# A two-layer attention and expert block: selection rounds, transposes, bias loads, weight splitting and gated outputs rearranged

## The chip, the core and the metric

The kernel runs on one core of a Trainium2 chip. Times are microseconds (us) on the device, from the profile of one execution or from repeated runs. The engines of the core are TensorE (PE: matmuls and transposes, with PEld for its weight loads), VectorE (DVE), ScalarE (ACT), GpSimd (POOL) and SyncE (SP, which issues DMAs here). Each runs its own queue in order and waits on semaphores. Lower is better.

## The reference, cut to what matters

Two layers, 512 tokens of width 1024, float32. Each layer mixes the tokens with three attention branches and then sends each token to two of 16 experts.

```python
for l in range(DEPTH):                                   # DEPTH = 2
    h = rms_norm(x, norm_mix_g[l])
    x = x + hybrid_mixer(h, ...)                         # three branches, gated
    h = rms_norm(x, norm_ffn_g[l])
    x = x + hier_moe(h, ...)                             # 16 experts, 2 a token

def hybrid_mixer(h, ...):
    aq, ak, av, bq, bk, bv, cq, ck, cv, iq, ik, iw = jnp.split(h @ w_in, split_points, axis=-1)
    oa = diff_attention(...)          # A: 4 heads, p = p1 - lambda * p2, all earlier chunks
    ob = sliding_sink_attention(...)  # B: 8 heads, a band of 3 chunks, a sink term
    oc = dsa_attention(...)           # C: 8 heads, the 128 best keys of each query
    y = jnp.einsum('bsnw,nwd->bsnd', jnp.stack([oa, ob, oc], axis=2), w_branch)
    gates = jax.nn.sigmoid(h @ w_gate + b_gate).reshape(bsz, seq, N_BRANCH, D_MODEL)
    return jnp.sum(gates * y, axis=2) @ w_out

# every branch adds a bias that depends on the distance of key and query:
s = jnp.einsum('bqhd,bqkd->bqhk', qb, k_sel) + bias_tab[t5_bucket(sel - q_pos)]
# C chooses its keys:
score = jnp.einsum('bqhk,bqh->bqk', jax.nn.relu(logits), wib)
_, sel = lax.top_k(score, top_k)      # top_k = 128
```

## The kernel before

Each layer goes through five stages. First the tokens are normalised and turned. Then `h @ w_in` is computed in seven column chunks (`P_CHUNKS`: index columns, A's queries and keys, B's queries, keys and values, C's queries, A's values). Then come 51 attention slots; then the output projection; then routing and experts.

Weights arrive in units of 256 rows by up to 512 columns in `raw` (three slots, issued by SyncE). GpSimd splits each unit into a high part `w_hi` (L671) and a low part `w_lo` (L675, two instructions of 128x512), and TensorE multiplies with three matmuls for each product (L770 to L772). GpSimd starts a unit when TensorE is through with the unit before last.

The attention has 48 jobs of a query tile of 128 each: four tiles for each of 4 A heads, 4 B pairs and 4 C pairs of heads. Slot s holds, on TensorE, the transposes of job s-2 (L949), the scores of job s (L938), the values of job s-3 (L960, L970), and then five or six groups of three dense matmuls of the gates and branch outputs. `turns` says whether the transposes of a job go through one or two fills of the bank T[0]; with two, the second stands behind the third dense group of the slot. VectorE in slot s does `soft` of job s (bias and score added, maximum: L1631, for C with its mask first, L1626), then `post` of job s-1 (L1644 or L1648, which norms the probabilities), then the rest: A's output rows (L1658 to L1672), low parts (L1685), branch outputs (L1696 to L1702). ScalarE in slot s copies the turned probabilities of job s-2 (L1301 or L1305), takes the exponentials of job s-1 (L1292), reads finished outputs and takes the tanh of the gates (L1344). The scores of job s wait for `soft` of job s-1; the transposes of job s wait for its `post`.

Branch C's choice of 128 keys takes 16 rounds of MAX8 and MATCH_REPLACE8 (L1591, L1592) for each of three tile rows, of 256, 384 and 512 columns, and a closing mask operation (L1595). `ROUNDS_AT` says how many rounds stand behind which projection chunk, 42 in all; the last six stand one each at the end of the slots 1 to 6.

The bias tiles are read from a staircase in DRAM by DMAs that SyncE issues (L542), two for a head: at the last projection chunk for the first two heads, later between the weight units, behind waits for `soft_done`.

A branch output (`branch_out`) is gated in place: `(tanh + 1) * y` is written to the bank G (L1698), the earlier branches are added (L1700, or L1702 for the last branch), and for the last branch ScalarE and VectorE split the sum into `hT_hi` (L1348) and `hT_lo` (L1706), from the bank.

The parts that the change touches, with the profile's line numbers:

## Time and profile before

| | |
|---|---|
| median of three runs | 1513.67 us (1513.46 to 1513.74) |
| the profiled execution | 1513.46 us, span 1511.7 us |
| mean granted TensorE clock | 0.983 of 2.4 GHz |
| busy: TensorE matmuls | 1428.4 us, 94% |
| VectorE | 708.3 us, 47% |
| GpSimd | 615.2 us, 41% |
| ScalarE | 440.4 us, 29% |
| first layer: projections, attention, output | 42 to 198, 198 to 478, 478 to 530 us |
| first layer: routing and experts | 530 to 745 us |
| second layer | the same stages 739.4 us later |

A busy TensorE is one whose matmuls overlap, so 94% is not the share of its peak. What counts is where it stands still. In the rows below a bracket such as `[2.67 <-PE bank L938]` is the idle time of the engine ahead of this instruction, and what ended it. `x2` at the end of a timeline row means that two instructions are merged in it.

### The profile page before, as it was taken

To read this page: it belongs to the slowest core of one execution; us is meant where nothing else is said; L and a number is where in the kernel's file an instruction comes from. 1 tells how busy PE (TensorE), PEld (TensorE's weight loads), DVE (VectorE), ACT (ScalarE), POOL (GpSimd) and SP (SyncE) were. 2 spreads that over 40 slices of the span, in tenths; PEclk is the share of its full clock that TensorE was granted. 3 is DMA by queue.
4 is the path that set the end of the run, shared out by engine and by line. 5 is a ranking of instruction groups with operands and counts; after the bars stand their busy time and mean duration, and the time that the engine had idled before them with its cause. 6 is when DMAs were issued, how large, how long until landed. Compare 5 with 4: busy or idle time off the path is not lost.

```text
span 1511.7 us, 18839 instructions
## 1 busy us (share of the span) xinstructions
PE 1428.4 (94%) x6658; PEld 998.7 (66%) x6658; DVE 708.3 (47%) x1881; ACT 440.4 (29%) x1126; POOL 615.2 (41%) x523
## 2 busy tenths in 40 slices
PE   4999999999999989999779999999999999899995
PEld 3778877777777865544366887777777777554442
DVE  3276865646674142212145677654557444222211
ACT  3323233333432131112143322333343313112111
POOL 2656654544345511222155565544443463122221
PEclk9999999999999999999979999999999999999998
DMA  4435322223212846999742242222222147399993
GB/s 146 142 96 149 106 65 79 67 76 93 86 57 71 297 159 209 297 331 325 210 134 70 57 124 84 74 63 74 88 83 74 64 147 288 114 320 307 321 313 101
DMA packets 148560, 225.27 MB, mean 149 GB/s; under 512 B 18480, under 2 KB 95722, under 8 KB 148458
## 3 DMA queue, kind: packets, MB, share of 16 engines
q1 hardware_dynamic: 136264, 198.58, 40.4%
q0 software_dynamic: 9648, 16.81, 4.7%
q10 hardware_dynamic: 2546, 8.57, 1.4%
q8 instruction: 57, 0.93, 0.2%
q14 instruction: 45, 0.37, 0.1%
HBM read 216.51 MB, written 31.25 MB: 164 GB/s over the span
## 4 chain that ended last, share of the span: by engine, by line
PE 86%; DVE 7%; issue 2%; ACT 2%; POOL 1%; DMA 1%; SPq 1%; POOLq 0%; DVEq 0%; ACTq 0%
PE bank L770 16%; PE bank L772 15%; PE bank L771 15%; PE bank L1023 15%; PE bank L1045 7%; PE bank L938 4%; PE bank L949 3%; PE bank L970 2%; PE bank L1009 2%; PE bank L960 1%; PE bank L893 1%; POOL w_lo L675 1%; DVE probs L1631 1%; DVE mixed L1471 1%; PE bank L906 1%
## 5 line engine op out<-in xcount | busy, mean ns | idle before, releaser
L675 POOL TENSOR_TENSOR w_lo<-raw,w_hi 128x512 fp32r<-128x512 f32 (+2 forms) x288 | 360.1, 1272 | 12.0
L671 POOL TENSOR_SCALAR w_hi<-raw 128x1024 fp32r<-128x1024 f32 (+2 forms) x144 | 151.8, 1054 | 460.2 <-PE bank L772 456.0
L1023 PE MATMUL bank<-work,ptmp 128*128 128x512 f32 x512 | 226.8, 596 | 1.9 <-ACT ptmp L1355 1.7
L770 PE MATMUL bank<-w_lo,hT_hi 128*128 128x512 f32 (+2 forms) x576 | 216.6, 376 | 4.6 <-POOL w_lo L675 4.6
L771 PE MATMUL bank<-w_hi,hT_lo 128*128 128x512 f32 (+2 forms) x576 | 212.3, 369 | 0.0
L772 PE MATMUL bank<-w_hi,hT_hi 128*128 128x512 f32 (+2 forms) x576 | 212.2, 368 | 0.0
L1023 PEld LDWEIGHTS bank<-work,ptmp 128*128 128x128 f32 x512 | 95.4, 191 | 110.9 <-issue 108.8
L770 PE MATMUL bank<-hT_lo,w_hi 128*128 128x512 f32 x384 | 159.2, 415 | 0.0
L772 PE MATMUL bank<-hT_hi,w_hi 128*128 128x512 f32 x384 | 150.7, 393 | 0.0
L771 PE MATMUL bank<-hT_hi,w_lo 128*128 128x512 f32 x384 | 150.0, 391 | 0.0
L770 PEld LDWEIGHTS bank<-w_lo,hT_hi 128*128 128x128 f32 x576 | 109.1, 189 | 29.0 <-issue 6.5
L772 PEld LDWEIGHTS bank<-w_hi,hT_hi 128*128 128x128 f32 x576 | 109.1, 189 | 18.0
L771 PEld LDWEIGHTS bank<-w_hi,hT_lo 128*128 128x128 f32 x576 | 109.2, 190 | 16.3
L1045 PE MATMUL bank<-work,pT 128*128 128x512 f32 x256 | 115.4, 593 | 1.9 <-DVE pT L1924 1.9
L712 POOL DMA_INDIRECT probs<-normed_dram,slot_token x32 | 33.3, 1041 | 202.0 <-PE bank L1009 174.4
L1908 DVE TENSOR_TENSOR sq<-sq,bank 128x256 f32<-128x256 f32 x32 | 13.4, 420 | 171.1 <-ACT sq L1432 171.1
L1432 ACT ACTIVATE sq<-bank 128x256 f32<-128x256 f32 x32 | 12.3, 385 | 262.2 <-PE bank L1023 262.2
L770 PEld LDWEIGHTS bank<-hT_lo,w_hi 128*128 128x128 f32 x384 | 72.2, 188 | 20.6 <-issue 8.3
L772 PEld LDWEIGHTS bank<-hT_hi,w_hi 128*128 128x128 f32 x384 | 72.1, 188 | 16.2
L771 PEld LDWEIGHTS bank<-hT_hi,w_lo 128*128 128x128 f32 x384 | 72.4, 188 | 12.4
L770 PE MATMUL bank<-oT_lo,w_hi 128*128 128x512 f32 x192 | 79.6, 414 | 0.5 <-DVE hT_lo L1706 0.5
L1045 PEld LDWEIGHTS bank<-work,pT 128*128 128x128 f32 x256 | 46.1, 190 | 48.3 <-issue 45.9
(288 smaller groups left out, 2183.3 us busy)
## 6 DMA issues: line engine op xcount, KB each, us to landing
work<-in_w_ff_gate SPq DMA_DIRECT2D x66, 512.0 KB, 6.9
work<-in_w_ff_up SPq DMA_DIRECT2D x66, 512.0 KB, 8.7
work<-in_w_ff_down SPq DMA_DIRECT2D x33, 1024.0 KB, 5.1
raw<-in_w_gate SPq DMA_DIRECT2D x48, 512.0 KB, 3.8
raw<-in_w_in SPq DMA_DIRECT2D x40, 512.0 KB, 3.6
raw<-in_w_branch SPq DMA_DIRECT2D x24, 512.0 KB, 3.7
raw<-in_w_out SPq DMA_DIRECT2D x16, 512.0 KB, 3.7
normed_dram<-mixed ACTq DMA_DIRECT2D x8, 512.0 KB, 2.6
```

The source lines that it names most:

```text
L671: nc.gpsimd.tensor_scalar(w_hi[:, two, :, 0:w], raw[:, slot, :, 0:w], 1.0, 0.0, ALU.mult, ALU.add).then_inc(split_hi, 1)
L675: last = nc.gpsimd.tensor_tensor(w_lo[:, two, kk, 0:w], raw[:, slot, kk, 0:w], w_hi[:, two, kk, 0:w].bitcast(F32), ALU.subtract)
L712: nc.gpsimd.indirect_dma_start(out=gather_rows[:, e % 2, :], out_offset=None, in_=xn_dram, in_offset=bass.IndirectOffsetOnAxis(ap=rows, ax ...
L770: nc.tensor.matmul(out_ap, s_hi, m_lo, start=start, stop=False)
L771: nc.tensor.matmul(out_ap, s_lo, m_hi, start=False, stop=False)
L772: return nc.tensor.matmul(out_ap, s_hi, m_hi, start=False, stop=stop)
L938: last = nc.tensor.matmul(S[m][:, 0:job.nk], q[r, job.u, job.i * P:(job.i + 1) * P], k[r, keys], start=True, stop=True)
L949: last = nc.tensor.transpose(T[0][:, col:col + P], prob_bufs[job.g % 3][:, mm, b * P:(b + 1) * P], ident[:, :])
L970: last = nc.tensor.matmul(O[HD * m:HD * (m + 1), job.i * P:(job.i + 1) * P], v, p[:, m, b * P:(b + 1) * P], start=(b == 0), stop=(b == len ...
L1009: last = nc.tensor.transpose(S[a][:, q * P:(q + 1) * P], gather_rows[:, e % 2, dt * P:(dt + 1) * P], ident[:, :])
L1023: last = nc.tensor.matmul(G[e % 2][:, :], et[:, e % 2, kt * P:(kt + 1) * P], work[:, n % RING, kk, :], start=(kt == 0), stop=(kt == KT - 1))
L1045: last = nc.tensor.matmul(G[2 + c][:, :], pT[:, e % 2, f * P:(f + 1) * P], w[:, f, c * 512:(c + 1) * 512], start=(f == 0), stop=(f == 1))
```

## The change

Five edits, none of which changes the arithmetic. The last six selection rounds go from the slots 1 to 6 to the last projection chunk. `turns` becomes 2 for all B and C jobs. The bias loads go from SyncE's queue to ScalarE's: four issues at chunk 5, two for a later A head, four for each pair, ahead of the exponentials of the first job of a head or pair. GpSimd's two subtractions of a unit become one of 1,024 columns. The gated branch is written over the gate in SBUF instead of the bank; with it the adds of the second and third branch, ScalarE's high part and VectorE's low part of the sum read from SBUF.

```diff
--- before.py
+++ after.py
@@ -40,7 +40,7 @@
 POW_AFTER = (5, 7, 10, 13)
-ROUNDS_AT = {1: 8, 2: 10, 3: 2, 4: 12, 5: 10}
+ROUNDS_AT = {1: 8, 2: 10, 3: 2, 4: 12, 5: 10, 6: 6}
 DENSE_ORDER = [("gate", 0, 0), ("gate", 0, 1), ("gate", 1, 0), ("gate", 1, 1), ("y", 0, 0), ("y", 0, 1),
                ("gate", 2, 0), ("y", 1, 0), ("y", 1, 1), ("gate", 2, 1), ("y", 2, 0), ("y", 2, 1)]
@@ -86,7 +86,7 @@
             self.tiles = list(range(self.i + 1))
         self.k0, self.nk = P * self.tiles[0], P * len(self.tiles)
         self.c0 = SEQ - self.nk
-        self.turns = 2 if self.name == "C" and 2 * self.nk > 512 else 1
+        self.turns = 1 if self.name == "A" else 2
 N_JOBS = (A_HEADS + (B_HEADS + C_HEADS) // 2) * TT
@@ -528,41 +524,6 @@
-            def bias_rows(l, gh, dst, done):
...
-            def bias_before(l, n):
-                if n == unit_at[("in", len(P_CHUNKS) - 1, 0)]:
-                    for h in range(2):
-                        bias_rows(l, h, bias[:, h, :], bias_in[h])
-                for u in range(1, A_HEADS - 1):
-                    if n == unit_behind(TT * u):
-                        sp.wait_ge(soft_done, TT * u)
-                        bias_rows(l, u + 1, bias[:, (u + 1) % 2, :], bias_in[(u + 1) % 2])
-                if n == unit_behind(A_JOBS - 2 * TT):
-                    sp.wait_ge(pair_set, 1)
-                    load_pair(l, 0)
-                for q in range((B_HEADS + C_HEADS) // 2 - 1):
-                    if n == unit_behind(A_JOBS + TT * q):
-                        sp.wait_ge(soft_done, A_JOBS + TT * q)
-                        load_pair(l, q + 1)
@@ -575,7 +536,6 @@
                     if l and n == unit_at[("out", 0, 0)]:
                         for s in late_sems:
                             sp.sem_clear(s)
-                    bias_before(l, n)
                     sp.dma_start(raw[:, n % RAW_SLOTS, :, 0:w],
                                  unit_source(units[n], l)).then_inc(raw_in[n % RAW_SLOTS], 16)
                     h = n - RAW_SLOTS
@@ -671,10 +631,8 @@
                 nc.gpsimd.tensor_scalar(w_hi[:, two, :, 0:w], raw[:, slot, :, 0:w], 1.0, 0.0,
                                         ALU.mult, ALU.add).then_inc(split_hi, 1)
                 pool.wait_ge(split_hi, n + 1)
-                for kk in range(UNIT_KT):
-                    last = nc.gpsimd.tensor_tensor(w_lo[:, two, kk, 0:w], raw[:, slot, kk, 0:w],
-                                                   w_hi[:, two, kk, 0:w].bitcast(F32), ALU.subtract)
-                last.then_inc(split_done, 1)
+                nc.gpsimd.tensor_tensor(w_lo[:, two, :, 0:w], raw[:, slot, :, 0:w],
+                                        w_hi[:, two, :, 0:w].bitcast(F32), ALU.subtract).then_inc(split_done, 1)
             pool.wait_ge(pre_half, 2)
             for l in range(DEPTH):
@@ -943,11 +901,9 @@
                 if m == 0:
                     pe.wait_ge(p_ready, job.g + 1)
                 pe.wait_ge(t_free, turn_fill[job.g, m])
-                for mm in range(2) if job.turns == 1 and job.pair is not None else (m,):
-                    for b in range(len(job.tiles)):
-                        col = (mm - m) * job.nk + b * P
-                        last = nc.tensor.transpose(T[0][:, col:col + P],
-                                                   prob_bufs[job.g % 3][:, mm, b * P:(b + 1) * P], ident[:, :])
+                for b in range(len(job.tiles)):
+                    last = nc.tensor.transpose(T[0][:, b * P:(b + 1) * P],
+                                               prob_bufs[job.g % 3][:, m, b * P:(b + 1) * P], ident[:, :])
                 last.then_inc(t_done, 1)
             def times_values(job):
@@ -1283,9 +1239,37 @@
                     act.wait_ge(relu_used, n - 3)
                 nc.scalar.activation(probs[:, n % 4, 0:nk], S[n % 2][:, 0:nk], ACT.Relu).then_inc(relu_done, 1)
+            def bias_rows(gh, dst, done):
+                if l == 0:
+                    act.wait_ge(stair_in, 16 * (gh + 1))
+                for half in range(2):
+                    c0 = bias_start(gh)
+                    c1 = SEQ - CHUNK if half == 0 else SEQ
+                    if half == 1 and c0:
+                        c0 += CHUNK
+                    r0 = CHUNK * half
+                    rows = stair[gh, 0:P * SPAN].rearrange("(p n) -> p n", n=SPAN)
+                    act.dma_start(dst[r0:r0 + CHUNK, c0:c1],
+                                  rows[r0:r0 + CHUNK, P - 1 + c0:P - 1 + c1]).then_inc(done, 16)
+            def load_bias(h):
+                bias_rows(h, bias[:, h % 2, :], bias_in[h % 2])
+            def load_pair(q):
+                for m in range(2):
+                    bias_rows(A_HEADS + 2 * q + m, pair_bias[q % 2][:, m, :], pair_in[q % 2])
             def exps(job):
                 g = job.g
                 act.wait_ge(soft_done, g + 1)
+                if job.name == "A" and job.i == 0 and 1 <= job.u < A_HEADS - 1:
+                    load_bias(job.u + 1)
+                if g == A_JOBS - 2 * TT:
+                    act.wait_ge(pair_set, 1)
+                    load_pair(0)
+                if job.pair is not None and job.i == 0 and job.pair < (B_HEADS + C_HEADS) // 2 - 1:
+                    load_pair(job.pair + 1)
                 w = job.nk + 1 if job.name == "B" else job.nk
                 for m in range(2):
                     p = prob_bufs[g % 3][:, m, 0:w]
@@ -1297,11 +1281,6 @@
                 act.wait_ge(t_done, turn_fill[job.g, m] + 1)
                 if job.g >= 2:
                     act.wait_ge(pv_done, job.g - 1)
-                if job.turns == 1 and job.pair is not None:
-                    nc.scalar.activation(pT_bufs[job.g % 2][:, 0:2, 0:job.nk],
-                                         T[0][:, 0:2 * job.nk].rearrange("p (m n) -> p m n", m=2),
-                                         ACT.Copy).then_inc(t_free, 1)
-                    return
                 nc.scalar.activation(pT_bufs[job.g % 2][:, m, 0:job.nk], T[0][:, 0:job.nk], ACT.Copy).then_inc(t_free, 1)
             def pair_hi(q, src):
@@ -1345,7 +1324,7 @@
                                                  bias=pcol[:, row:row + 1]).then_inc(g_free, 1)
                 for dt in range(KT):
                     act.wait_ge(y2_sum, dt + 1)
-                    nc.scalar.activation(hT_hi[:, dt, :], G[dt % 4][:, :], ACT.Copy, scale=0.5).then_inc(y2_hi, 1)
+                    nc.scalar.activation(hT_hi[:, dt, :], gates[2][dt], ACT.Copy, scale=0.5).then_inc(y2_hi, 1)
             def et_out(e):
                 act.wait_ge(et_turned, 2 * e + 1)
@@ -1393,6 +1372,9 @@
                 for c in range(len(P_CHUNKS)):
                     if c >= 1:
                         turned_out(c - 1)
+                    if c == 5:
+                        load_bias(0)
+                        load_bias(1)
                     for n in range(4 if c == 1 else 0):
                         index_relu(n)
                     chunk_out(c)
@@ -1692,18 +1673,19 @@
                 v.wait_ge(g_done, 4 * k + t + 1)
                 v.wait_ge(g_free, 4 * dense_chunk("gate", n, c) + t + 1)
                 gate = gates[n][dt]
+                gated = nc.vector.scalar_tensor_tensor(gate, gate, 1.0, G[t][:, :], ALU.add, ALU.mult)
                 if n == 0:
-                    nc.vector.scalar_tensor_tensor(gate, gate, 1.0, G[t][:, :], ALU.add, ALU.mult).then_inc(g_free, 1)
+                    gated.then_inc(g_free, 1)
                     return
-                link(nc.vector.scalar_tensor_tensor(G[t][:, :], gate, 1.0, G[t][:, :], ALU.add, ALU.mult))
+                link(gated)
                 if n == 1:
-                    nc.vector.tensor_tensor(gates[0][dt], gates[0][dt], G[t][:, :], ALU.add).then_inc(g_free, 1)
+                    nc.vector.tensor_tensor(gates[0][dt], gates[0][dt], gate, ALU.add).then_inc(g_free, 1)
                 else:
-                    nc.vector.tensor_tensor(G[t][:, :], gates[0][dt], G[t][:, :], ALU.add).then_inc(y2_sum, 1)
+                    nc.vector.tensor_tensor(gate, gates[0][dt], gate, ALU.add).then_inc(y2_sum, 1)
             def mixed_lo(dt):
                 v.wait_ge(y2_hi, dt + 1)
-                nc.vector.scalar_tensor_tensor(hT_lo[:, dt, :], G[dt % 4][:, :], 0.5, hT_hi[:, dt, :].bitcast(F32),
+                nc.vector.scalar_tensor_tensor(hT_lo[:, dt, :], gates[2][dt], 0.5, hT_hi[:, dt, :].bitcast(F32),
                                                ALU.mult, ALU.subtract).then_inc(g_free, 1)
             def attention():
@@ -1729,8 +1711,6 @@
                     for kind, n, c, _, t, _, _, last_of_bank, _ in groups_of(s):
                         if kind == "y" and last_of_bank:
                             branch_out(n, c, t)
-                    if 1 <= s <= len(rounds) - rounds_done:
-                        top_round(*rounds[rounds_done + s - 1])
                 for c in range(2):
                     for t in range(4):
                         branch_out(2, c, t)
```

Three places show how rows move on the queues. First, VectorE at the end of the projections of the first layer. `ISA probs,job_neg<-bias,bank` is the softmax step (`soft`) of the first jobs, with the accumulator read behind each; MAX and MATCH_REPLACE are a round. Before:

```order
L1591 MAX top<-score 128x8
L1592 MATCH_REPLACE score<-top,score 128x512
L1631 ISA probs,job_neg<-bias,bank 128x128
L1631 ISA job_neg 128x1
L1631 ISA probs,job_neg<-bias,bank 128x128
L1631 ISA job_neg 128x1
...
L1640 RECIPROCAL job_inv<-job_sum 128x2
L1642 TENSOR_SCALAR job_mix<-job_sum,job_inv,neg_lam 128x1
L1644 SCALAR_TENSOR_TENSOR probs<-probs,job_mix 128x128
L1591 MAX top<-score 128x8
L1592 MATCH_REPLACE score<-top,score 128x512
```

After:

```order
L1573 MAX top<-score 128x8
L1574 MATCH_REPLACE score<-top,score 128x512
L1573 MAX top<-score 128x8
L1574 MATCH_REPLACE score<-top,score 128x512
L1577 TENSOR_SCALAR score<-score 128x512
L1612 ISA probs,job_neg<-bias,bank 128x128
L1612 ISA job_neg 128x1
L1612 ISA probs,job_neg<-bias,bank 128x128
```

The first softmax step of the attention stood ahead of the six rounds and now stands behind them and behind the closing mask operation on `score`.

Second, ScalarE around the exponentials of job 8 (the first tile of the third A head, 128 columns). Before:

```order
L1305 ACTIVATE pT<-bank 128x384
L1292 ACTIVATE probs,job_sum<-probs,job_neg 128x512 x2
L1335 ACTIVATE oT_hi<-bank,sub_gain 128x512
L1305 ACTIVATE ptmp<-bank 128x512
L1292 ACTIVATE ptmp,job_sum<-ptmp,job_neg 128x128 x2
L1305 ACTIVATE pT<-bank 128x128
```

After:

```order
L1314 ACTIVATE oT_hi<-bank,sub_gain 128x512
L1284 ACTIVATE ptmp<-bank 128x512
L1253 DMA bias<-staircase_dram 64x448
L1253 DMA bias<-staircase_dram 64x512
L1253 DMA sq<-staircase_dram 64x192 x4
L1276 ACTIVATE ptmp,job_sum<-ptmp,job_neg 128x128 x2
L1284 ACTIVATE pT<-bank 128x128
```

Six DMA issues stand between the copy of job 7's turned probabilities and the exponentials of job 8. Pairs of heads have four in that place.

Third, VectorE in the last branch. Before:

```order
L1698 SCALAR_TENSOR_TENSOR bank<-work,bank 128x512
L1702 TENSOR_TENSOR bank<-X,bank 128x512
L1698 SCALAR_TENSOR_TENSOR bank<-work,bank 128x512
L1702 TENSOR_TENSOR bank<-X,bank 128x512
L1706 SCALAR_TENSOR_TENSOR hT_lo<-bank,hT_hi 128x512
```

After:

```order
L1676 SCALAR_TENSOR_TENSOR work<-work,bank 128x512
L1684 TENSOR_TENSOR work<-X,work 128x512
L1676 SCALAR_TENSOR_TENSOR work<-work,bank 128x512
L1684 TENSOR_TENSOR work<-X,work 128x512
L1688 SCALAR_TENSOR_TENSOR hT_lo<-work,hT_hi 128x512
```

The order is the same; the rows now write and read `work` in SBUF where they wrote and read the bank.

## Rows read from the trace of the kernel before

**Rows 1.** The page, part 1: busy us, share of the span, instructions.

```profile
PE 1428.4 (94%) x6658; PEld 998.7 (66%) x6658; DVE 708.3 (47%) x1881; ACT 440.4 (29%) x1126; POOL 615.2 (41%) x523
```

**Rows 2.** Timeline of TensorE: start, us, engine, line, operation, out<-in, count, idle.

```profile
229.65 0.55 PE L949 MATMUL bank<-ident,probs 128*128 128x128 f32 x3 [0.99 <-DVE probs L1644]
...
429.08 0.44 PE L949 MATMUL bank<-ident,probs 128*128 128x128 f32 x2 [0.78 <-DVE probs L1648]
```

**Rows 3.** Timeline of VectorE, the selection rounds.

```profile
185.55 0.69 DVE L1591 MAX8 top<-score 128x8 f32<-128x512 f32 x1
186.36 0.68 DVE L1592 MATCH_REPLACE8 score<-top,score 128x512 f32<-128x512 f32 x1
...
226.61 0.43 DVE L1595 TENSOR_SCALAR score<-score 128x512 f32<-128x512 f32 x1
```

**Rows 4.** Timelines of VectorE and TensorE at the first jobs' scores.

```profile
189.70 0.29 DVE L1631 CUSTOM_DVE_ANT_0 probs<-bias,bank 128x128 f32<-128x128 f32 x1 [2.67 <-PE bank L938]
...
193.07 0.70 PE L938 MATMUL bank<-work 64*128 64x256 f32 x4
```

**Rows 5.** Timelines of SyncE's queue and of ScalarE, before the last chunks.

```profile
146.01 2.41 SPq L542 DMA_DIRECT2D bias<-staircase_dram  x4
...
160.79 0.60 ACT L1242 ACTIVATE mixed<-bank 128x512 f32<-128x512 f32 x1 [0.54 <-PE bank L772]
```

**Rows 6.** Timeline of TensorE; stretches with busy us and granted clock (PEclk).

```profile
566.65 0.60 PE L1032 MATMUL bank<-ident,sq 128*128 128x128 f32 x2 [2.73 <-DVE sq L1908]
...
566.79:570.20 3.41, 3.36 (x6) 1.45 (x7) 0.84 (x2) 0.00 (x0) 0.00 (x0) 0.50 0.53 184
...
1305.21 0.44 PE L1032 MATMUL bank<-ident,sq 128*128 128x128 f32 x2 [2.73 <-DVE sq L1908]
...
1305.20:1309.00 3.80, 3.58 (x10) 1.70 (x11) 0.92 (x2) 0.00 (x0) 0.00 (x0) 1.00 0.41 138
```

**Rows 7.** Timeline of TensorE, a B slot, then a C slot.

```profile
303.61 0.50 PE L770 MATMUL bank<-hT_lo,w_hi 128*128 128x512 f32 x1
...
307.16 0.38 PE L949 MATMUL bank<-ident,ptmp 128*128 128x128 f32 x2
...
430.56 0.50 PE L770 MATMUL bank<-hT_lo,w_hi 128*128 128x512 f32 x1
...
432.74 0.49 PE L949 MATMUL bank<-ident,probs 128*128 128x128 f32 x3
...
434.46 0.38 PE L949 MATMUL bank<-ident,probs 128*128 128x128 f32 x2
```

**Rows 8.** Timelines of VectorE and TensorE at job 8.

```profile
238.10 0.35 DVE L1644 SCALAR_TENSOR_TENSOR ptmp<-ptmp,job_mix 128x128 f32<-128x128 f32 x1
...
240.89 0.27 PE L949 MATMUL bank<-ident,ptmp 128*128 128x128 f32 x1
```

**Rows 9.** Timeline of GpSimd, units of 256 and of 512 columns.

```profile
119.25 1.42 POOL L675 TENSOR_TENSOR w_lo<-raw,w_hi 128x256 fp32r<-128x256 f32 x2
...
469.49 2.55 POOL L675 TENSOR_TENSOR w_lo<-raw,w_hi 128x512 fp32r<-128x512 f32 x2
```

**Rows 10.** Waits of TensorE: us in total, times, longest.

```profile
PE bank L770 <- POOL w_lo L675: 4.6, 4, 1.6
```

**Rows 11.** Timelines of VectorE and GpSimd where both want their operands.

```profile
408.01 2.68 DVE L1648 TENSOR_SCALAR probs<-probs,job_inv 128x512 f32<-128x512 f32 x2
...
427.20 1.82 DVE L1648 TENSOR_SCALAR probs<-probs,job_inv 128x384 f32<-128x384 f32 x2
...
427.53 2.63 POOL L675 TENSOR_TENSOR w_lo<-raw,w_hi 128x512 fp32r<-128x512 f32 x2
```

**Rows 12.** Timelines of VectorE and GpSimd in the last branch.

```profile
470.36 0.69 DVE L1702 TENSOR_TENSOR bank<-X,bank 128x512 f32<-128x512 f32 x1
...
474.29 0.68 DVE L1706 SCALAR_TENSOR_TENSOR hT_lo<-bank,hT_hi 128x512 fp32r<-128x512 f32 x1
...
473.96 1.06 POOL L671 TENSOR_SCALAR w_hi<-raw 128x1024 fp32r<-128x1024 f32 x1 [1.92 <-PE bank L772]
```

More of the change, by code:

```diff
@@ L171, in groups_of @@
         return dense[in_slots * s // SLOTS:in_slots * (s + 1) // SLOTS]
-    def unit_behind(s):
-        return unit_at[groups_of(s)[0][0:4]] + UNITS_K
     ctx = ExitStack()
@@ L1597, in _ @@
             rounds = [(i, r) for i in range(1, TT) for r in range(TOP_K // 8)]
-            rounds_done = sum(ROUNDS_AT.values())
             def soft(job):
```

14 lines of the change are left out of this document (removed).

## The prediction

> **What bounds the kernel now.** I read the busy shares first. TensorE's matmuls are busy 94% of the span [rows 1], so a gain must come from its few gaps, and any new wait ahead of it is paid in full. Next I read TensorE's timeline in the attention stretch, 198 to 478 us in the first layer, where all five edits act (the second layer repeats it 739.4 us later). Its slots are regular: transposes of job s-2, scores of job s, values of job s-3, then 15 or 18 dense matmuls. It stands still where VectorE is late: before 229.65 for 0.99 us and before 429.08 for 0.78 us [rows 2]. Third, VectorE's timeline: how much room it has before TensorE needs it. Last, ScalarE's and GpSimd's, for what the moved DMA issues and the merged subtraction meet. The profiled execution took 1513.46 us (span 1511.7), the median is 1513.67; I add to the first and the two agree within 0.02%, so I keep its figure.
>
> **1. Six selection rounds move in front of attention.** At present ten rounds of the 512-wide row end at 187.04 (186.36 + 0.68). A round takes 1.51 us: the last one runs from 185.55 to 187.04 and a hand-over of 0.03 follows [rows 3]. Then VectorE idles 2.67 us and starts the first softmax step at 189.70; it ends about 190.2. The second job's scores start on TensorE at 193.07 and may not start before that step is done [rows 4]. With six more rounds (9.1 us) and the closing mask operation (0.43, the row at 226.61) in front, VectorE is free at 187.04 + 9.1 + 0.5 = 196.6.
>
> The four bias DMAs that now stand on ScalarE's queue ahead of the last query chunk's copies push VectorE back too. SyncE took 2.41 us to issue these four [rows 5]. ScalarE had 0.54 us idle before that chunk's first copy at 160.79; it catches up part of the other 1.9 because it waited between copies. I take 1.0 (bounds 0 and 1.9). The first softmax step so ends at 196.6 + 1.0 + 0.5 = 198.1, and TensorE, ready at 193.07, waits **5.0 us** a layer (4.0 to 6.0). Nothing hides it: all dense work of the slot stands behind the scores on the same queue. Two layers: +10.0.
>
> What goes is the 0.99 us wait before 229.65: it comes from the sixth job slot, where a round and the mask stood ahead of softmax. Without them (1.9 us) that step is early enough, and ScalarE's exponentials are next. -1.0 a layer, -2.0.
>
> **2. The clock after that stop.** In the first layer a stop of 2.73 us before 566.65 is followed by 3.41 us at a granted clock of 0.50, the 1.2 GHz level; in the second layer the same stop before 1305.21 is followed by 1.00, which is 2.4 GHz [rows 6]. A stop of 5.0 us is nearly twice as long, so I expect the fall. At half speed 3.41 us do 1.7 us less work: +1.7 a layer, +3.4 (bounds 0 and 3.4). The Trainium skill ("TensorE: Matmul & The Clock Gate", Part 1) says that idleness returns the engine to 1.2 GHz and sustained work releases it; the trace agrees in one of its two equal cases.
>
> **3. Transposes of a pair split in two turns.** 16 jobs of branch B and 8 of C change in a layer. The trace has both forms. One turn: dense work starts at 303.61 and the next slot at 307.16, 3.55 us for 15 matmuls. Two turns: from 430.56 to 434.46 it is 3.90 with three transposes inside [rows 7]. At the slot's head a transpose costs 0.11 (0.49 for three against 0.38 for two), so these three would have cost 0.33 there; 3.90 - 3.55 - 0.33 = 0.02. For 48 jobs +1.2 (bounds 0 and 5). ScalarE's extra copy waits for mid-slot; what stands behind it (a tanh of a gate, the copy of the output bank) is wanted by TensorE a slot later.
>
> **4. Bias loads on ScalarE.** 36 DMA issues of a layer now stand ahead of the exponentials of a head's or pair's first job, 0.60 each by the SyncE row. SyncE's queue loses them, and no row shows TensorE waiting for it, so nothing comes back. Job 8 gets six, 3.6 us: its last normalising step now ends at 238.10 + 0.35 = 238.45 and TensorE takes it at 240.89 [rows 8], 2.44 of room, so +1.1 a layer, +2.2. The seven jobs that get four issues lose 2.4 us, which is about the room that job 8 has, and I put them at zero. If an issue on ScalarE cost 0.35 the whole term would be zero (six of them are under 2.44); at 0.8 it is +2.4 for job 8 and 0.8 for each of the seven, 16 in two layers.
>
> **5. One GpSimd subtraction instead of two.** The two of a 512-wide unit take 2.55, the two of a 256-wide unit 1.42 [rows 9]: 1.13 for 512 columns more, so a start costs about 0.15 and the merged one takes 2.4. TensorE waits for GpSimd at four places, 4.6 us in all [rows 10]; that gives about -0.1 each, -0.5 in all.
>
> Against it stands what VectorE does meanwhile. Two normalisations of 384 columns start at 427.20. The second meets the subtraction that began at 427.53 and the pair takes 1.82; TensorE's wait before 429.08 follows. At 408.01 two of 512 columns take 2.68 [rows 11]. So a VectorE step that comes while GpSimd holds the operands waits for that instruction's end, which is now 2.4 us after its start and not 1.27. Both places have under 0.1 us of room: +1.05 and +1.1 a layer, **+4.3** (bounds 0 and 8; most other meetings have over a microsecond of room, or are with the second half, where nothing changes). The Trainium skill says it as a rule ("SBUF — State Buffer", on the shared port pair): whichever of the two starts first holds the pair for its whole instruction, and the other fully blocks. These rows agree.
>
> **6. The gated branches go to SBUF.** At the last branch, VectorE's add (L1702) and low part (L1706) now read one operand from PSUM and take 0.69 and 0.68, though GpSimd subtracts from 469.49 to 472.04 [rows 9, 12]. After the change both operands are in SBUF, and they are exposed like the rows of part 5. Walked through [rows 12]: the add of 470.36 waits until the merged subtraction ends at 471.9, ends at 472.4; next add and low part run to 474.3; GpSimd's w_hi of 473.96 follows until 475.4 and holds the third add to 475.9; GpSimd, already waiting, subtracts until 478.3; and the low part of 474.29 ends at 478.85 instead of 474.97. TensorE's last branch needs it at 475.1 for its second bank. From then on the low parts keep ahead, so TensorE loses **3.8 us** a layer, +7.6 (bounds 0, if VectorE always starts first, and 9). The second half of these steps has over 5 us until the output projection needs it. The Trainium skill ("VectorE: DVE Perf Modes", the TRN2 errata) gives 58 fixed cycles for an SBUF source and 120 for PSUM, by which each of these would gain 65 ns and the tail half a microsecond; this trace has 0.69 us with a PSUM operand, and shows no such gain to count on.
>
> **Sum.** 10.0 - 2.0 + 3.4 + 1.2 + 2.2 - 0.5 + 4.3 + 7.6 = +26.2, so 1539.7 us.
>
> **Rivals.**
> - The holds hurt little: parts 5 and 6 depend on which engine starts first within tenths, and every earlier shift moves that. Without 4.3 and with 0.5 for the tail: +14.8, 1528.3. For it: many meetings with room now. Against it: GpSimd's starts are tied to TensorE's progress, as VectorE's are, so the meetings should recur. 0.22.
> - The clock holds after the stop: +22.8, 1536.3. For it the second layer's row. 0.10.
> - The DMA issues push normalisations into the merged subtraction, as with a job whose step would then begin just behind its start: up to 2.3 and 1.1 us at two places a layer, +6.8, 1546.5. 0.15.
> - Faster: the stop at the second scores doesn't come, because VectorE gets through sixteen rounds early. Then only the gain at 229.65, the shorter subtraction and the 1.2 of part 3 remain, with holds that hide: -1.3, 1512.2. It needs the rounds to end before 192.6, four microseconds sooner than 1.51 us each allow. 0.03.
> - No change, if such losses and gains cancel: 0.03.
>
> The forecast has 0.47. The range from 1523 to 1549 takes in the bounds of parts 1, 5 and 6 and the first three rivals. A change within 0.2% (3 us) is what this kernel's measurements can't tell from none: faster 0.03, same 0.03, slower 0.94.
>
> **What would show it.** Right: a gap of about 5 us on TensorE before the second job's scores, released by the first softmax step, then 3.4 us at 0.50; no gap at the seventh job's transposes; ScalarE's DMA issues about 0.6 each; normalisations that last until a GpSimd instruction of 2.4 us ends; a wait of 3 to 4 us in the last branch. Wrong: softmax of the first job starting before 192.6, adds of 0.69 beside a running subtraction, or gaps at each split job's second turn.

## The result, and the profile after

The changed kernel takes 1551.46 us (median of four runs, 1549.14 to 1557.81) against 1513.70 before: a ratio of 1.0251, 95% interval 1.0219 to 1.0285, or 37.8 us slower. The forecast was 1539.7 with a range up to 1549. The sign and most places were right; the size was too small, by 11.8 us against the median and 10.1 against the profiled execution. That execution took 1549.75 us, 36.3 more than the profiled one of before, and this difference can be followed place by place.

The page's busy shares, as in [rows 1]:

```profile
PE 1442.6 (93%) x6658; PEld 1002.9 (65%) x6658; DVE 749.6 (48%) x1881; ACT 449.0 (29%) x1174; POOL 596.2 (39%) x379
```

VectorE is busy 41.3 us longer with the same 1881 instructions. It does no more work: its instructions last longer. The sixteen low parts of the last branch (L1706, now L1688) alone take 1609 ns each instead of 685; the rows below show what holds them. TensorE's 14.2 us more of "busy" for the same 6658 matmuls are mostly the clock: the stretches at a granted clock of 0.50 add up to 73 us instead of 53. Who waits for whom says it in one view (TensorE's waits: us in total, times, longest):

```profile
PE bank L896 <- DVE job_neg L1612: 9.1, 2, 4.5
PE bank L905 <- DVE probs L1629: 8.4, 7, 1.7
PE bank L728 <- DVE hT_lo L1688: 6.6, 5, 2.5
...
PE bank L905 <- DVE ptmp L1625: 3.6, 2, 1.8
...
PE bank L728 <- POOL w_lo L634: 1.1, 2, 0.5
PE bank L851 <- POOL w_lo L634: 1.0, 2, 0.5
```

The first row is the stop at the second job's scores, 4.5 us a layer. The normalisations of pairs (L1629) cost 8.4 us and the low parts of the last branch (L1688) 6.6. The wait for GpSimd's low parts, 4.6 us in [rows 10], has shrunk to 2.1. In time, TensorE's stops of 0.7 us and more in the first layer's attention, and one of the second:

```profile
196.76 1.23 PE L896 MATMUL bank<-work 64*128 64x256 f32 x4 [4.54 <-DVE job_neg L1612]
...
246.92 0.33 PE L905 MATMUL bank<-ident,ptmp 128*128 128x128 f32 x1 [1.81 <-DVE ptmp L1625]
...
403.05 0.33 PE L905 MATMUL bank<-ident,probs 128*128 128x128 f32 x1 [0.79 <-DVE probs L1629]
...
421.63 0.66 PE L905 MATMUL bank<-ident,probs 128*128 128x128 f32 x4 [0.94 <-DVE probs L1629]
...
440.85 0.55 PE L905 MATMUL bank<-ident,probs 128*128 128x128 f32 x3 [1.64 <-DVE probs L1629]
...
487.95 0.47 PE L728 MATMUL bank<-oT_lo,w_hi 128*128 128x512 f32 x1 [0.72 <-DVE hT_lo L1688]
...
492.07 0.50 PE L728 MATMUL bank<-oT_lo,w_hi 128*128 128x512 f32 x1 [2.48 <-DVE hT_lo L1688]
...
1114.93 0.33 PE L905 MATMUL bank<-ident,probs 128*128 128x128 f32 x1 [1.68 <-DVE probs L1629]
```

Of these only the one before 440.85 has an ancestor in [rows 2], the 0.78 before 429.08; the 0.99 before 229.65 is gone. What holds VectorE at 440 us and in the last branch (timelines of VectorE and GpSimd):

```profile
437.94 2.86 DVE L1629 TENSOR_SCALAR probs<-probs,job_inv 128x384 f32<-128x384 f32 x2
438.19 2.38 POOL L634 TENSOR_TENSOR w_lo<-raw,w_hi 128x1024 fp32r<-128x1024 f32 x1
...
483.79 2.08 DVE L1684 TENSOR_TENSOR work<-X,work 128x512 f32<-128x512 f32 x1
482.92 2.40 POOL L634 TENSOR_TENSOR w_lo<-raw,w_hi 128x1024 fp32r<-128x1024 f32 x1
...
489.18 2.83 DVE L1688 SCALAR_TENSOR_TENSOR hT_lo<-work,hT_hi 128x512 fp32r<-128x512 f32 x1
488.80 2.66 POOL L634 TENSOR_TENSOR w_lo<-raw,w_hi 128x1024 fp32r<-128x1024 f32 x1
```

In each pair VectorE's step ends 0.2 to 0.6 us behind the end of the subtraction that it met: the pair of normalisations takes 2.86 instead of the 1.82 of [rows 11], the add 2.08 and the low part 2.83 instead of the 0.69 and 0.68 of [rows 12].

And the granted clock behind five stops, then behind two equal ones where nothing happens (stretch, busy us of each engine, granted clock in the third column from the end):

```profile
196.60:200.00 3.40, 3.23 (x9) 2.20 (x10) 1.58 (x9) 0.88 (x4) 0.00 (x0) 0.53 0.03 7
247.75:251.10 3.35, 3.35 (x15) 2.87 (x12) 2.74 (x13) 0.80 (x4) 0.00 (x0) 0.54 0.52 157
442.30:445.60 3.30, 3.30 (x10) 2.58 (x9) 1.28 (x7) 1.03 (x4) 0.00 (x0) 0.54 0.37 134
951.46:957.60 6.14, 6.14 (x16) 4.42 (x17) 1.47 (x7) 0.86 (x4) 0.61 (x1) 0.50 0.00 1
1247.90:1251.20 3.30, 3.30 (x10) 2.15 (x8) 1.64 (x3) 0.64 (x1) 0.00 (x0) 0.53 0.42 155
1003.10:1006.50 3.40, 3.40 (x19) 2.50 (x20) 2.20 (x9) 1.26 (x5) 0.00 (x0) 1.00 0.48 154
492.10:495.50 3.40, 3.14 (x13) 2.25 (x14) 2.50 (x4) 0.63 (x1) 0.00 (x0) 1.00 0.41 154
```

Subtracting the start times of the same matmul in both traces (at the second scores 196.76 - 193.07) gives how late TensorE is at each place, and the steps between places are the prices:

| place | layer 1 | layer 2 | both | forecast |
|---|---|---|---|---|
| projections, before attention | -0.9 | -0.8 | -1.7 | -0.5 |
| stop at the second scores | 4.6 | 4.6 | 9.2 | 10.0 |
| clock behind that stop | 1.6 | 3.0 | 4.6 | 3.4 |
| wait before the seventh job's transposes | -1.2 | -1.2 | -2.4 | -2.0 |
| job 8: six loads | 2.0 | 2.0 | 4.0 | 2.2 |
| other jobs with loads (403, 1115, 1160 us) | 0.9 | 2.9 | 3.8 | 0 |
| split transposes | 1.1 | 1.0 | 2.1 | 1.2 |
| holds at 421 and 440 us | 2.2 | 2.2 | 4.4 | 4.3 |
| last branch | 3.9 | 4.0 | 7.9 | 7.6 |
| clock behind job 8, 440 us, last branch | 3.2 | 1.1 | 4.3 | 0 |
| from there to the layer's end | -1.7 | 2.4 | 0.7 | 0 |
| small rest | -0.4 | -0.3 | -0.7 | 0 |
| sum | 15.3 | 20.9 | 36.2 | 26.2 |

### The profile page after: what moved, and what is told of

The parts are those of the page before. It is cut to its first block, busy times and chain, and to the rows that moved or that the text cites. A ratio compares the mean times of both kernels' runs of the same rounds, so it can differ in the third digit from the quotient of the medians.

```text
span 1548.0 us, 18777 instructions
## 1 busy us (share of the span) xinstructions
PE 1442.6 (93%) x6658; PEld 1002.9 (65%) x6658; DVE 749.6 (48%) x1881; ACT 449.0 (29%) x1174; POOL 596.2 (39%) x379
## 3 DMA queue, kind: packets, MB, share of 16 engines
q1 hardware_dynamic: 129864, 191.11, 37.8%
## 4 chain that ended last, share of the span: by engine, by line
PE 79%; DVE 10%; issue 3%; ACT 3%; ACTq 1%; POOL 1%; SPq 1%; DMA 1%; POOLq 0%; DVEq 0%
PE bank L979 14%; PE bank L728 14%; PE bank L730 13%; PE bank L729 13%; PE bank L1001 7%; PE bank L896 4%; PE bank L905 2%; PE bank L926 2%; PE bank L965 2%; DVE score L1574 2%; DVE top L1573 1%; PE bank L916 1%; ACTq L1253 1%; DVE probs L1629 1%; PE bank L851 1%
## 5 line engine op out<-in xcount | busy, mean ns | idle before, releaser
L631 POOL TENSOR_SCALAR w_hi<-raw 128x1024 fp32r<-128x1024 f32 (+2 forms) x144 | 159.2, 1105 | 509.0 <-PE bank L730 505.1
L634 POOL TENSOR_TENSOR w_lo<-raw,w_hi 128x1024 fp32r<-128x1024 f32 (+2 forms) x144 | 333.1, 2313 | 12.0
L728 PE MATMUL bank<-hT_lo,w_hi 128*128 128x512 f32 x384 | 164.4, 428 | 0.0
L896 PE MATMUL bank<-work 64*128 64x256 f32 (+3 forms) x384 | 73.7, 461 | 9.1 <-DVE job_neg L1612 9.1
```

The costliest lines, as they stand in the source:

```text
L631: nc.gpsimd.tensor_scalar(w_hi[:, two, :, 0:w], raw[:, slot, :, 0:w], 1.0, 0.0, ALU.mult, ALU.add).then_inc(split_hi, 1)
L634: nc.gpsimd.tensor_tensor(w_lo[:, two, :, 0:w], raw[:, slot, :, 0:w], w_hi[:, two, :, 0:w].bitcast(F32), ALU.subtract).then_inc(split_done, 1)
L728: nc.tensor.matmul(out_ap, s_hi, m_lo, start=start, stop=False)
L896: last = nc.tensor.matmul(S[m][:, 0:job.nk], q[r, job.u, job.i * P:(job.i + 1) * P], k[r, keys], start=True, stop=True)
```

## The experiments

Theory: each edit makes its own stops, as in the table; a VectorE step is held to the end of the GpSimd instruction that it meets, and a stop can cost the clock once more. Rivals: the edits cost only together; or loads and operands are cheap by themselves. All runs below are timed beside the kernel before, whose median was 1513.9 to 1514.9 us.

**One edit alone, on the kernel before.** Four runs, then the fifth.

```
e1   ROUNDS_AT = {..., 5: 10, 6: 6}
e2   - for kk in range(UNIT_KT): tensor_tensor(w_lo[:, two, kk, 0:w], ...)
     + tensor_tensor(w_lo[:, two, :, 0:w], ...)
e3   branch_out, hT_hi, mixed_lo: G[t] -> gates[n][dt]
e4   sp.dma_start(bias rows) -> act.dma_start(bias rows), ahead of exps
e5   turns = 1 if name == "A" else 2
```

> The kernel before with the selection-round edit alone (six rounds moved in front of attention). Theory 'each stop is its own, and each stop may drop the clock': the second scores wait about 4.1 us a layer (the changed kernel shows 4.54 with the bias loads also in front), a stretch of 3.4 to 6.8 us at a granted clock of 0.50 follows (+1.6 to +3.0, as in the two layers of the changed kernel), and the wait before the seventh job's transposes goes (-1.2): +4.5 to +6 a layer, +9 to +12 in all, 1523 to 1526 us. Rival 'the parts only cost together': under +5 us in all, the stop being shorter or made good later in the slot.

> The kernel before with the merged GpSimd subtraction alone. Theory: the merged instruction of 2.4 us is by itself what holds VectorE at three places of a layer (near 402, 409 and 429 us of the kernel before), +0.9, +1.1 and +1.1, against a gain of 1.1 near 132 us where GpSimd now gets its work done ahead of VectorE's 2048-column product: +2 a layer, +4 in all with no clock change, up to +8 with a fall of the clock behind one stop of each layer; 1517 to 1522 us. Rival 'the holds come only because other edits shifted VectorE': the gain alone stays, -2 to -3 us, 1511.

> The kernel before with the gated branch outputs in SBUF alone. Theory 'what makes the tail dear is the product of this edit with the merged subtraction': with subtractions of 1.3 us each contested step waits at most 1.3 us and TensorE's last branch loses 0 to 1.5 us a layer; 0 to +3 in all, 1514 to 1517 us. Rival 'the edit is dear by itself': the 3.8 us a layer that the changed kernel lost in its last branch are there in full, +7.6, 1521 us.

> The kernel before with the bias loads on ScalarE's queue alone. Theory: six issues of 0.61 us each stand ahead of job 8's exponentials, 3.7 us against 2.44 us of room: 0.9 to 1.3 us a layer, and up to 1.3 more where the late normalising step falls on a subtraction of GpSimd (1.3 us here, 2.4 in the changed kernel); no other job pays: +2 to +5 in all, 1516 to 1519 us. Rival 'the loads are hidden, and what job 8 lost in the changed kernel was the merged subtraction alone': within 1 us of before.

> The kernel before with the transposes of every pair split in two turns, alone. Theory: the split itself costs what the trace of the changed kernel shows, 0.02 us at most of the slots and 0.75 once: +0.3 to +1.1 us a layer, +0.6 to +2.2 in all. Rival 'the split hides a cost of its own': the changed kernel was 37.8 us slower and four edits alone give 10.1, 5.4, 6.1 and 5.5, 27 together; if edits only add, this one must give the missing 10 us.

| edit alone | median us | ratio | 95% interval |
|---|---|---|---|
| rounds | 1524.56 | 1.0063 | 1.0051 to 1.0076 |
| merged subtraction | 1519.84 | 1.0032 | 1.0021 to 1.0042 |
| outputs in SBUF | 1520.61 | 1.0041 | 1.0027 to 1.0054 |
| loads on ScalarE | 1520.00 | 1.0035 | 1.0021 to 1.0050 |
| split transposes | 1516.38 | 1.0015 | 1.0006 to 1.0024 |

Each edit is slower by itself, so the rival "only together" falls for each; with the split at 2.3 us, "edits only add" does not give the missing ten either. The ratios sum to 28 us of the 37.8.

The loads cost slightly more than the 2 to 5 us that I expected, and one part of that expectation is wrong: "no other job pays". Beside the stops of 0.73 us at job 8 in each layer, their trace has new ones at three further jobs, before 396.32, 1051.33 and 1138.38 us. The first of them (timelines of TensorE, VectorE and GpSimd):

```profile
396.32 0.44 PE L913 MATMUL bank<-ident,probs 128*128 128x128 f32 x2 [0.71 <-DVE probs L1643]
...
393.69 2.57 DVE L1643 TENSOR_SCALAR probs<-probs,job_inv 128x128 f32<-128x128 f32 x2
...
393.66 2.52 POOL L639 TENSOR_TENSOR w_lo<-raw,w_hi 128x512 fp32r<-128x512 f32 x2
```

So a job with four issues pays with halved subtractions too. The late pair of normalisations meets both halves in turn and takes 2.57 us instead of 0.48 (the same form at 389.58 in the kernel before).

The third is a miss of the theory. I expected 0 to 3 us for the outputs in SBUF beside halved subtractions, and it cost 6.2. VectorE's add in the last branch of that kernel (timeline), against 0.69 with a PSUM operand in [rows 12]:

```profile
470.42 0.98 DVE L1703 TENSOR_TENSOR work<-X,work 128x512 f32<-128x512 f32 x1
472.03 1.07 DVE L1703 TENSOR_TENSOR work<-X,work 128x512 f32<-128x512 f32 x1
474.34 1.27 DVE L1703 TENSOR_TENSOR work<-X,work 128x512 f32<-128x512 f32 x1
...
477.34 0.66 PE L770 MATMUL bank<-oT_lo,w_hi 128*128 128x512 f32 x1 [1.85 <-DVE hT_lo L1707]
```

The low part behind the third add (475.53) takes 1.75 instead of 0.68. No hold is as long as a merged subtraction, but they follow each other on VectorE and add up to a stop of 1.85 us a layer, behind which, in the first, the clock is at half for 3.41 us. The Trainium skill ("SBUF — State Buffer", SBUF: two separate sides) says that the lock binds VectorE operations with two SBUF inputs when GpSimd reads SBUF; this pair of traces agrees: the same add takes 0.69 with one operand in PSUM and 0.98 to 1.27 with both in SBUF.

**Merged subtraction and outputs in SBUF together.**

> The kernel before with both the merged GpSimd subtraction and the gated outputs in SBUF. Rival 'they only add': 5.4 + 6.1 = 11.5 us, ratio 1.0076. Theory 'they multiply': the stop in the last branch grows from 1.65 us a layer (the one with halved subtractions, clock apart) to the 3.8 of the changed kernel, so 4 us more in two layers: 15.5 us, ratio 1.010 (1.009 to 1.0115).

1529.95 us, ratio 1.0101 (1.0086 to 1.0115): 15.3 us, as the theory had it, against 11.0 from the two ratios added. The two waits of the last branch are 0.71 and 2.46, those of the changed kernel, instead of one of 1.85. The timing so has 4 us of interaction. The traces place some 2 of them in the last branch: TensorE loses 3.3 and 2.6 us there in the two layers with halved subtractions and 4.6 and 3.5 with the merged one. Where the rest arises is not shown.

**One edit taken out of the changed kernel.** The first two use the lines of e2 and e1 backwards, the others those of e4 and e3.

> The changed kernel with the GpSimd subtraction in two halves again; the other four edits stay. Rival 'edits only add': 5.4 us less than the changed kernel, ratio to before 1.0215. Theory 'the merged subtraction multiplies the others' cost': besides its own 5.4 it takes 4 us with it in the last branch and 1 us a layer at job 8, whose late normalising step met it: 11 to 13 us less, ratio 1.0165 to 1.018.

Ratio 1.0204 (1.0186 to 1.0221): 7 us less than the changed kernel, where the theory wanted 11 to 13. The theory's 1.0165 to 1.018 lie outside the interval, and 1.0215 of "edits only add" lies inside. Its trace has what I left out. With halves the last branch still waits 1.84 us in each layer. At job 8 and at 440 us the stops shrink in the first layer alone, to 0.75 and 0.70; in the second they are 1.94 before 1000.99 and 1.87 before 1196.01, no shorter than the 1.81 and 1.64 of the changed kernel, and both are followed by a stretch at 0.50. Smaller holds add up at some of the places; they do not simply vanish.

> The changed kernel with the six selection rounds back at the ends of the first job slots; the other four edits stay. Theory: this edit stands by itself, since its stop is far ahead of the others: 10 us less than the changed kernel, as the edit alone cost, ratio 1.0185 (1.017 to 1.020). Rival 'the early stop also shifts every later meeting of VectorE and GpSimd': the difference is under 7 or over 13 us.

Ratio 1.0153 (1.0138 to 1.0169), outside the theory's 1.017 to 1.020: 14.8 us less than the changed kernel by the ratios and 13.0 by the medians, which is the rival's number (over 13). But its mechanism is not there: the later stops of this kernel are 1.80, 0.78, 0.94, 1.63, 0.71 and 2.48, those of the changed kernel to 0.01, and the two profiled spans differ by 10.7 us (1548.0 and 1537.3). The changed kernel's own interval is 10 us wide. The traces speak for the edit's own cost, and the surplus of up to 4 us is open.

> The changed kernel with the bias loads back on SyncE's queue; the other four edits stay. Theory 'late by the issues, then held': with the loads go the waits of TensorE at job 8 (2.0 us a layer), at the 256-column step near 403 us (1.2 a layer), the one of 1.68 at 1113 us of the second layer, and the half-clock stretch that follows job 8 in the first (1.6): 9.5 us less than the changed kernel, 1 more if the first softmax step also comes 0.5 us a layer earlier; ratio 1.018 to 1.0195. Rival 'only the issue time counts': what the edit cost alone, 5.5 us less, ratio 1.0215.

Ratio 1.0165 (1.0145 to 1.0185), 13 us less, spans 10.9 apart; the theory wanted 1.018 to 1.0195, which the interval (up to 1.0185) touches, and "only the issue time" wanted 1.0215 and falls. In its trace the stops before 246.92, 403.05 and 1114.93 are gone, and those at 421, 440 and in the last branch are there unchanged. So the loads own the first group. The stop at the second scores is 4.52 us without the loads and 4.54 with them: the 1.0 us that I gave the loads ahead of attention was nothing in this kernel. (On the kernel before, where no such stop absorbs it, the loads ahead of attention made TensorE 0.5 us later a layer, from 175.6 us on.) How they make the stop at job 8, from the changed kernel's timelines of ScalarE, VectorE and GpSimd:

```profile
240.29 1.10 ACTq L1253 DMA_DIRECT2D bias<-staircase_dram  x2
241.49 2.50 ACTq L1253 DMA_DIRECT2D sq<-staircase_dram  x4
244.03 0.40 ACT L1276 ACTIVATE ptmp<-ptmp,job_neg 128x128 f32<-128x128 f32 x1 [3.21 <-issue]
...
245.46 1.41 DVE L1625 SCALAR_TENSOR_TENSOR ptmp<-ptmp,job_mix 128x128 f32<-128x128 f32 x1
...
244.37 2.35 POOL L634 TENSOR_TENSOR w_lo<-raw,w_hi 128x1024 fp32r<-128x1024 f32 x1
```

(`sq` is the tile in which the pairs' biases lie.) The six issues take 3.6 us, 0.60 each, as estimated. The exponentials and the last normalising step are late by 3.3, beyond the 4.1 by which TensorE is late itself (245.46 against the 238.10 of [rows 8]), and by then GpSimd's subtraction, begun at 244.37, has the operands, so the step takes 1.41 us instead of the 0.35 of [rows 8]. Two things in a row: lateness eats the room, the hold comes on top. The second layer's stop before 1114.93 is the same with four issues. Its rows:

```profile
1111.36 0.41 ACT L1276 ACTIVATE probs<-probs,job_neg 128x129 f32<-128x129 f32 x1 [2.83 <-issue]
...
1112.47 2.40 DVE L1629 TENSOR_SCALAR probs<-probs,job_inv 128x128 f32<-128x128 f32 x2
...
1112.23 2.37 POOL L634 TENSOR_TENSOR w_lo<-raw,w_hi 128x1024 fp32r<-128x1024 f32 x1
```

The two instructions that took 0.48 near 389 us of the kernel before (the same form, no subtraction running) take 2.40 here, since they begin 0.24 us behind the subtraction.

> The changed kernel with the gated outputs back in PSUM; the other four edits stay. Theory 'the merged subtraction and the SBUF operands multiply': TensorE's two waits of the last branch (0.72 and 2.47 a layer), the longer one at 440 us (1.64, of which about 0.8 is this edit's) and the clock stretch of 3.4 us behind the branch go: 3.2 to 4.5 a layer, 7 to 9 in all and up to 1.6 for the clock; ratio 1.0185 to 1.0205. Rival 'the edit only adds': 6.1 us less, ratio 1.021 or more.

Ratio 1.0186 (1.0162 to 1.0210), 9.8 us less and inside the theory's bounds; "only adds" at 1.021 is just at the interval's edge, so the timing does not exclude it. The waits of the last branch are gone, but the one before 440.67 is still 1.65: I had given 0.8 of it to this edit, and it owns none.

**Loads behind the exponentials.**

```
 def exps(job):
-    load_bias / load_pair
     for m in range(2): exp(...)
+    load_bias / load_pair
```

> The kernel before with the bias loads on ScalarE's queue, but in each job behind the two exponentials instead of ahead of them; the three loads before attention stand as in the changed kernel. Theory: TensorE's waits came because the exponentials, and with them the normalising step, were late by 3.7 or 2.4 us; behind the exponentials only ScalarE's copy of the transposes meets the issues, which TensorE wants later: within 2 us of before, ratio 1.000 to 1.0015 (the loads alone cost 1.0035 ahead of the exponentials). Rival 'any 3.7 us on ScalarE's queue costs the same': ratio 1.003 or more.

1516.25 us, ratio 1.0012 (1.0000 to 1.0025), against 1.0035 ahead of them. At job 8 two of the six issues begin at 236.32 and 236.81, beside the exponentials and without delaying them, and the other four, 2.50 us, at 237.52; VectorE's step takes 0.35 again and TensorE does not wait. The same work on the same queue costs about a third, perhaps nothing: the order inside the queue decides, and the rival falls.

**The length of the stop, and the clock.** Four and five of the six rounds in front (`6: 4`, `6: 5`).

> The kernel before with four of the six rounds in front of attention. With six and the closing mask operation the second scores waited 4.05 us; without two rounds (1.52 each) and the mask (0.46) the stop should be 0.55. Theory 'a stop this short leaves the clock alone': +0.55 - 1.2 a layer, -1.3 in all, ratio 0.999, and no stretch at 0.50 between 190 and 480 us in either layer. Rival 'any added stop there drops the clock': +1.6 more a layer, ratio 1.001.

> The kernel before with five of the six rounds in front of attention. The stop should be 2.1 us. Theory 'the fall goes with length, and near 2 us it comes in some cases only': +2.1 - 1.2 = +0.9 a layer and one stretch of 3.4 us at 0.50 (+1.6) in one of two layers: +3.4 in all, ratio 1.002 (1.001 to 1.0035). Rival 'only stops above 4 us drop the clock here': +1.8, no stretch at 0.50 in attention. Rival 'every stop above 1.5 us does': +5.0, ratio 1.0033, in both layers.

TensorE's second scores with four, five and six rounds (timelines of the three kernels, in this order), and the stretch behind the stop with five and with six:

```profile
194.20 0.70 PE L938 MATMUL bank<-work 64*128 64x256 f32 x4 [0.60 <-DVE job_neg L1631]
```

```profile
194.86 0.70 PE L938 MATMUL bank<-work 64*128 64x256 f32 x4 [2.07 <-DVE job_neg L1631]
...
194.90:201.70 6.80, 6.80 (x31) 4.80 (x32) 4.94 (x17) 2.08 (x9) 3.62 (x3) 1.00 0.11 43
```

```profile
197.61 1.23 PE L938 MATMUL bank<-work 64*128 64x256 f32 x4 [4.05 <-DVE job_neg L1631]
...
197.70:202.30 4.60, 4.60 (x12) 3.23 (x13) 1.47 (x7) 0.77 (x4) 0.00 (x0) 0.50 0.03 5
```

The stops are 0.60, 2.07 and 4.05, as 1.52 a round and 0.46 for the mask foretold. Four rounds: 1.0000 (0.9989 to 1.0011), by which neither 0.999 nor 1.001 falls; its trace has no stretch at 0.50 in attention, as the theory said. Five: 1.0028 (1.0017 to 1.0039). The profiled execution with five has no fall behind the stop in either layer; six has one in both. With five the theory wanted one fall and "only stops above 4 us" none, but that rival's +1.8 us is too little for the measured 4.2; "every stop above 1.5 us" has the time (1.0033) and not the trace. The profiled execution was 1.6 us under the median, so others may have falls that it lacks; one trace can't tell. The four scores take 0.70 us at full clock and 1.23 at half. Over all 17 profiles of this study, within attention: none of 85 stops of 0.56 to 0.99 us was followed by a stretch at 0.50; 20 of 38 between 1.62 and 2.48 were; all 10 of 4.05 and more were, for some of them from within the stop on. For the middle group the length does not tell: in the changed kernel the same stop of 1.81 at job 8 was followed by half clock in the first layer and by 1.00 in the second. That was also the finding of [rows 6], which I had used for one stop only.

**A version that beats both.** Three rounds in front, the other three at the first job slots' ends, and the subtraction merged for 256-column units alone; then the same with four subtractions a 512-column unit.

```
ROUNDS_AT = {..., 5: 10, 6: 3}
if w < 512:  one tensor_tensor over both halves
else:        two (e11) or four of 256 columns (e12)
```

> The kernel before with three of the six rounds moved in front of attention instead of all six (the other three at the ends of the first three job slots) and the subtraction merged for the units of 256 columns alone. Theory: VectorE is free at 187.04 + 3 x 1.52 = 191.6 and ends the first softmax step at 192.2, 0.9 us before TensorE wants it, so there is no stop; the wait before the seventh job's transposes goes (-1.2 a layer) and the gain near 132 us stays (-0.9 to -1.2 a layer): -4 to -5 us, ratio 0.997. Rival 'a shift of the meetings of VectorE and GpSimd takes it back': ratio 0.999 to 1.001.

> As the kernel with three rounds and the small merge, with each 512-column unit's subtraction in four instructions of about 0.7 us instead of two of 1.27. Theory 'a VectorE step is held to the end of the GpSimd instruction that it meets': the hold is at most 0.7 us now, TensorE's waits before 429 us (0.78) and near 409 shrink or go, and the GpSimd work is 0.3 us longer a unit, which idle time hides: 0.5 to 2 us a layer faster than the kernel with halves, ratio 0.995 to 0.9965. Rival 'VectorE can lose to each of the four in turn': equal to or slower than that kernel.

1510.41 us, ratio 0.9971 (0.9961 to 0.9980), and 1509.39 us, 0.9969 (0.9956 to 0.9982). Both are faster than the kernel before, by 0.3%; between the two the timing can't tell, so the rival "VectorE can lose to each of the four in turn" is not excluded by it. With three rounds the trace has both gains in both layers: 1.1 us where the stop of 1.62 near 133 us was, and 1.2 before the seventh job's transposes. For the quarters the traces tell more: the wait of 0.78 in [rows 2] is 0.78 with halves and 0.27 with quarters, as VectorE's pair of normalisations now takes 1.23 instead of 1.82 [rows 11].

```profile
427.73 0.55 PE L953 MATMUL bank<-ident,probs 128*128 128x128 f32 x3 [0.78 <-DVE probs L1652]
```

```profile
427.12 0.55 PE L954 MATMUL bank<-ident,probs 128*128 128x128 f32 x3 [0.27 <-DVE probs L1653]
```

## Why the prediction was too small, point by point

- **Part 1, the rounds.** Right: 4.54 and 4.53 us against 5.0 forecast, released by the first softmax step. The 1.0 for loads ahead of attention was nothing; the run with the loads back on SyncE shows it. The wait before the seventh job's transposes went, -1.2 a layer.
- **Part 2, the clock. This step failed in its reach.** The fall behind the long stop came (4.6 us against 3.4; the second layer's stretch was 6.83 us). But I priced the clock for that stop alone. The stops that the sum itself made elsewhere, of 1.6 to 2.5 us, were followed by half clock too in three cases: 4.3 us that the sum has at 0. The rule of the Trainium skill cited in part 2 ("TensorE: Matmul & The Clock Gate", Part 1) is borne out in that each stretch at 0.50 inside attention begins in a stop or shortly behind one; I did not apply it to my own later terms.
- **Part 4, the loads. This step failed in size.** The issue was 0.60 us as read, and job 8's lateness was right. Wrong was "the seven jobs that get four issues ... I put them at zero", and job 8 had no hold in it. Measured: 4.0 us at job 8 and 3.8 at other jobs, 7.8 against 2.2. This is the mechanism of the third rival, which I gave 0.15 and 6.8 us; the run with the loads back on SyncE shows that it happened beside the forecast's other terms, and the one with the loads alone that it does not need the merged subtraction. It was no alternative to them, and the rival should have been a term.
- **Part 3, the split.** 2.1 us against 1.2 in the trace, 2.3 alone. Most slots cost 0.02 to 0.1; one slot of B costs 0.8 in each layer. I took one slot of B and one of C for all 24.
- **Part 5, the merged subtraction.** 4.4 us at the two places against 4.3. The gain was larger than -0.5: near 132 us the single subtraction (130.06, 1.34 us) is ahead of VectorE's product of 2048 columns, which waits in its place (3.27 us instead of 2.72). In the kernel before the second of two halves waited behind that product (3.51 us for the pair). TensorE's stop of 1.62 there is gone, and one of 0.51 comes a little later.
- **Part 6, the last branch.** 7.9 us against 7.6. The two long holds of the walk came as walked: the first add takes 2.08 and a low part 2.83. That the sum fits to a few tenths is in part luck: the hold on the third add by `w_hi` hardly came (0.82 at 488.43), and the wait of 0.72 for the first bank was not in the walk. The lower bound of 0 was too kind: even halved subtractions leave 1.85 a layer.
- **The range.** 1549 lay above the sum by 9; the two missed terms alone are 9.9 (4.3 + 5.6), and they fell on the same side. The clock of the later stages, -1.7 us in the first layer and +2.4 in the second, nearly cancels.

Left open: which stop of 1.6 to 2.5 us drops the clock, and the surplus of up to 4 us with the rounds back. The sum of the five edits alone is 28 us; the merged subtraction and the outputs in SBUF together add 4 more, some 2 of them traced to the last branch. The rest, near 5, is no larger than the intervals, so that an interaction of all five is neither shown nor excluded.

## What to carry to other kernels

A stop's price is its length plus the clock behind it; price both for every stop of 1.6 us and more that the sum predicts, not for the longest alone. A delay that still fits in a step's room is free only if the step's new place does not meet an instruction that holds its operands: check the new place, not just the room. When work must go on a busy queue, put it behind the instruction that the critical engine waits for: here that cut 5.3 us to 1.8 (0 to 3.8).

## What the runs showed of the hardware that I had not expected

A row of VectorE operations with both operands in SBUF can be held by short GpSimd instructions again and again (0.98, 1.07 and 1.27 us for three adds against 0.69), so that shortening the other engine's instructions limits each hold and not their sum. The hold works both ways: beside these adds GpSimd's two halves took 3.00 us (469.55) instead of 2.55, and its high part of 512 columns took 1.80 us instead of the 0.63 of the one before it (129.35) beside VectorE's 2048-column product in the changed kernel.

```profile
132.23 1.80 POOL L631 TENSOR_SCALAR w_hi<-raw 128x512 fp32r<-128x512 f32 x1 [0.83 <-PE bank L730]
...
130.27 3.27 DVE L1536 TENSOR_TENSOR mixed<-mixed,head_rs 128x2048 f32<-128x2048 f32 x1
```
